# A mixer, memory and expert layer on one core: finer slots for the expert weights, one test of the overflow count, an earlier first product

## The chip, the cores and the metric

The kernel runs on one core of a Trainium2 chip. The metric is device time in microseconds: three runs of the kernel before gave 951.84, 952.05 and 953.39 us, median 952.05. Besides these runs one execution was profiled, and every duration below that is not one of the three comes from it.

## The reference, cut to what matters

One layer over 640 tokens (512 of a new stream, 8 x 16 of running streams), width 1024, all in fp32:

```python
h = rms_norm(x, norm_mix); z = h @ w_in                 # u, q, k, v
x = x + concat(rms(glu(gelu(ssm_scan(u)))), rms(band_attention(q, k, v))) @ w_out
x = x + memory_attend(x, mem_k, mem_v)                  # 4 heads, 256 memory tokens
xn = rms_norm(x, norm_ffn)
g = argmax(xn @ router_g)                               # 1 of 4 groups
e1, e2 = top_k((xn @ router_e)[g], 2)                   # 2 of its 8 experts
y = x + sum(w_e * (silu(xn @ wg[e]) * (xn @ wu[e])) @ wd[e] for e in (e1, e2))
```

There are 32 experts; each has a gate and an up matrix of 1024 x 256 and a down matrix of 256 x 1024, that is 3 MB in fp32, 96 MB in all. All of them are read.

## The kernel before, in words

Every engine has one program, and semaphores order them. TensorE's order of products is written out by hand (`pe_order`), the queue of loads on SyncE (SP) likewise.

**Start.** SP loads the column constants, the first 128 tokens of the transposed input, the first dense weight `W[0]` in two halves of 1 MB (L708, L709), then the other 512 tokens in one load (L710). VectorE (DVE) multiplies the first tile by the norm's gain (L1899), then all the others (L1902). TensorE (PE) makes the five products `u` (L892, 8 slices of the contraction for each tile of 128 tokens, two instructions for each slice). Its line L892 waits for the half of the weight, and before tile 1 for the scaling of all other tokens.

**Middle.** Further dense products (L862), the state-space scan, band attention, the memory's keys and values, and cross attention. The cached memory keys and values of the eight samples come through `load_mem_keys` (L814) and `load_mem_values` (L828), two samples at a time; the products that read the keys are at L1294, those that read the values at L1309.

**Experts.** Experts are ranked by how many tokens chose them, and are worked on in 17 blocks of 128 rows (`BLOCKS`, in the order `TURN`): a block holds one expert with 128 rows, two with 64, or four with 32. Experts 0 to 4 have a fixed place; the others are placed by a table that DVE writes at run time (L2506), and SP reads the number of the expert to load from it. Blocks 14 and 16, the last, hold four experts, block 15 one. For block k, PE turns the gathered rows (L545), makes the gate products and then the up products (both L551), turns the hidden rows (L557) and makes the down products (L563) in two halves. ACT takes tanh (L1673), copies the hidden rows (L1678) and the result (L1683); POOL gathers the rows of a later block (L1838) and scatters the result to a scratch in HBM (L1843). The last block's result is not scattered: products with one-hot matrices (L652) add it.

**The ring of weights.** An expert has one buffer of 2 MB for gate and up together and one of 1 MB for down; there are five of each (`RING`), 15 MB. `moe_loads` runs on SP:

```python
for k in range(NB_MAIN):
    following = [n + RING for n, _, _ in columns(k) if n + RING < NE]
    ...
    sp.wait_ge(moe["gu_half"], 2 * k + 2)     # both halves of block k are done
    ... load gate+up of each following place  # L527
    sp.wait_ge(moe["dn_half"], 2 * k + 2)
    ... load down of each following place     # L531
```

The first 11 MB are issued when the last cross-attention rows are turned (L508 to L510), the other 4 MB after the last output product (L515 to L517).

**Overflow.** If more tokens choose an expert than its rows hold, up to 14 overflow blocks (`NOV`) follow. PE, DVE, ACT and SP each run a loop of 14 passes with a test in it; POOL has 14 tests written out:

```python
nov = pe.value_load(ov_regs[0:1, NOV:NOV + 1], min_val=0, max_val=NOV)
with pe.Fori(0, NOV) as v:
    with pe.If(v < nov):
        ...
```

**End.** When all scatters have landed, POOL signals (L1868); SP reads the scratch back, 1 MB for each tile of 128 tokens (L851, three buffers); DVE adds the first expert's rows (L2651), ACT scales the second's (L1698), POOL adds those (L1872), DVE adds the one-hot products (L2659), and ACT stores the tile (L1701).

Of the kernel before, what the change touches and what calls it, by code (L numbers as in the profile page):

```python
# [18 lines left out]
ALU = mybir.AluOpType  # L19
# [3 lines left out]
P = 128  # L23
D = 1024
# [21 lines left out]
FF = 256  # L46
# [6 lines left out]
RING = 5  # L53
# [11 lines left out]
NFIX = 3  # L65
NONE = 4096.0
GU0_LOADS = -(-NE // RING)
# [122 lines left out]
W_LOADS = list(W_SLOT)  # L190

# [20 lines left out]
def program(nc, x_t, x_rows, mem_t, mem_rows, dense_w, exp_gu, exp_dn, ck_t, cv, cmk_t, cmv, cols, k_gain, mk_gain,  # L212
# [3 lines left out]
    with ctx:  # L216
# [86 lines left out]
        UT = at(R + 6656, G, NCH)  # L303
        BL = [at(R + 9216 + 1024 * i, HP, L, GC) for i in range(2)]
# [82 lines left out]
        sm_rows = [at(VR + MD * i, MD) for i in range(2)]  # L387
# [6 lines left out]
        def rt(*dims):  # L394
# [5 lines left out]
        gu_buf = [at(o, KT, 512) for o in (4096, QT, R, R + 15616, 0)]  # L400
        dn_buf = [at(o, 2, D) for o in (QT + 4096, R + 19712, R + 21760, 8192, 10240)]
# [6 lines left out]
        yg = [at(R, 2, D), at(R + 2 * D, 2, D), dn_buf[2]]  # L408
# [13 lines left out]
        names = ("xT_landed xT_rest_landed w0_half_landed x_landed consts_landed ssm_landed bias_moved consts_built x_squared rstd_x_ready hT_ready "  # L422
                 "qk_stats qk_factor qk_normed k_stored0 k_stored1 v_stored u_stored0 u_stored1 U_turned b_ready w_ready "
                 "kpad_ready kt_landed0 kt_landed1 state_ready gelu_sq gelu_step gelu_th "
                 "e_stored zero_set zero_landed glu_th "
                 "row_max p_normed diag_ready inv_ready qblk_ready kc0 kc1 vc0 vc1 "
                 "mem_landed mem_squared rstd_m_ready memT_ready mk_stats mk_factor mk_normed mk_stored memT_landed m_stored0 m_stored1 "
                 "sq_ready rstd_g_ready branch_scaled  rstd_1_ready  mq_normed "
                 "kc2 kc3 vc2 vc3 qblk2_ready "
                 "rstd_2_ready xn_ready xn_stored0 xn_stored1 logits_ready "  # L430
# [18 lines left out]
        def done(eng, key):  # L449
# [37 lines left out]
                     "gu_l0 gu_l1 gu_l2 gu_l3 gu_l4 dn_l0 dn_l1 dn_l2 dn_l3 dn_l4 yg_landed0 yg_landed1 yg_landed2 first_added second_scaled both_added oh_done all_stored "  # L487
# [14 lines left out]

        def moe_loads(sp):

            done(sp, ("smT", NB // 2 - 1))
            sp.wait_ge(S["mk_stored"], 16)
            for n in range(3):
                sp.dma_start(gu_buf[n], exp_gu[n]).then_inc(moe[f"gu_l{n}"], 16)  # L508
                sp.dma_start(dn_buf[n], exp_dn[n]).then_inc(moe[f"dn_l{n}"], 16)
            sp.dma_start(gu_buf[3], exp_gu[3]).then_inc(moe["gu_l3"], 16)  # L510

            done(sp, ("mo", 9))
            sp.wait_ge(S["xn_stored0"], 48)
            sp.wait_ge(S["xn_stored1"], 32)
            sp.dma_start(dn_buf[3], exp_dn[3]).then_inc(moe["dn_l3"], 16)  # L515
            sp.dma_start(gu_buf[4], exp_gu[4]).then_inc(moe["gu_l4"], 16)
            sp.dma_start(dn_buf[4], exp_dn[4]).then_inc(moe["dn_l4"], 16)  # L517


            sp.wait_ge(S["tables_ready"], 1)  # L520
            for k in range(NB_MAIN):
                following = [n + RING for n, _, _ in columns(k) if n + RING < NE]
                experts = [sp.value_load(place_expert[0:1, PLACES[n]:PLACES[n] + 1], min_val=0, max_val=NE - 1) for n in following]
                if following:
                    sp.wait_ge(moe["gu_half"], 2 * k + 2)
                for n, e in zip(following, experts):
                    sp.dma_start(gu_buf[n % RING], exp_gu[bass.ds(e, 1)].rearrange("e p k n -> (e p) k n")).then_inc(moe[f"gu_l{n % RING}"], 16)  # L527
                if following:
                    sp.wait_ge(moe["dn_half"], 2 * k + 2)
# [169 lines left out]
        def _(sp):  # L699
# [138 lines left out]
            for load, bs in ((load_mem_keys, (2, 3)), (load_mem_values, (1, 3, 2)), (load_mem_keys, (4, 5, 6, 7)),  # L838
                             (load_mem_values, (4, 5, 6, 7))):
                for b in bs:  # L840
                    load(b)
# [1901 lines left out]
```

## Time and profile before

| | |
|---|---|
| three runs, us | 951.84, 952.05, 953.39 (median 952.05) |
| profiled execution, us | 949.68 |
| its span, us | 947.9 |
| mean granted TensorE clock | 0.971 |
| PE busy | 867.5 us, 92% |
| weight loads (PEld) | 495.7 us, 52% |
| DVE, ACT, POOL busy | 42%, 22%, 17% |
| DMA packets | 43854, 218.61 MB, mean 231 GB/s |
| expert stage, 680 to 860 us | 383 to 427 GB/s in steps of 20 us |

The span is the time from the first to the last instruction; the execution's own time is 1.8 us longer, and it is 2.4 us below the median of the three runs. PE's busy share is high because almost everything is a product; time can only be won where PE stands still, or where it waits at a low clock. A gap has two sides: what ended it (the releaser that the views of waits name), and whether that releaser was itself late because it was started late or because what it runs on was full. The DMA share is a mean over 16 engines: a share of 1 says that all work, a lower one can mean that few do.

### The profile page before, as it was taken

To read this page: it belongs to the slowest core of one execution; us is meant where nothing else is said; L and a number is where in the kernel's file an instruction comes from. 1 tells how busy PE (TensorE), PEld (TensorE's weight loads), DVE (VectorE), ACT (ScalarE), POOL (GpSimd) and SP (SyncE) were. 2 spreads that over 40 slices of the span, in tenths; PEclk is the share of its full clock that TensorE was granted. 3 is DMA by queue.
4 is the path that set the end of the run, shared out by engine and by line. 5 is a ranking of instruction groups with operands and counts; after the bars stand their busy time and mean duration, and the time that the engine had idled before them with its cause. 6 is when DMAs were issued, how large, how long until landed. Compare 5 with 4: busy or idle time off the path is not lost.

```text
span 947.9 us, 13290 instructions
## 1 busy us (share of the span) xinstructions
PE 867.5 (92%) x4914; PEld 495.7 (52%) x4914; DVE 400.7 (42%) x1085; ACT 209.4 (22%) x503; POOL 165.0 (17%) x227
## 2 busy tenths in 40 slices
PE   5999999999999999899998999999899999982854
PEld 2444446555447554454544965557566556551521
DVE  1652388747457544454434432337841211110105
ACT  0321133221535233420111421121011111110102
POOL 0132310000126520231111200010111111110004
PEclk9999999999999999999999999999999999995987
DMA  9663042455770614751533063268899999998895
GB/s 350 270 139 72 34 121 84 165 211 152 282 306 1 267 61 153 276 179 59 212 129 133 2 226 130 112 246 352 344 418 408 393 422 424 424 422 343 330 373 199
DMA packets 43854, 218.61 MB, mean 231 GB/s; under 512 B 6925, under 2 KB 13589, under 8 KB 31296
## 3 DMA queue, kind: packets, MB, share of 16 engines
q1 hardware_dynamic: 33648, 188.56, 50.8%
q0 software_dynamic: 8128, 21.35, 7.1%
q10 hardware_dynamic: 2016, 7.86, 2.1%
q8 instruction: 40, 0.66, 0.3%
q14 instruction: 22, 0.18, 0.1%
HBM read 194.84 MB, written 27.68 MB: 235 GB/s over the span
## 4 chain that ended last, share of the span: by engine, by line
PE 83%; DMA 11%; DVE 2%; issue 1%; ACT 1%; POOL 1%; SPq 0%; ACTq 0%; POOLq 0%; DVEq 0%
PE banks L862 34%; PE banks L551 12%; PE banks L1241 7%; PE banks L563 5%; DMA arena<-in_exp_gu 5%; PE banks L892 3%; DMA arena<-in_ck_t 2%; PE banks L1222 2%; DMA arena<-in_x_t 1%; PE banks L545 1%; PE banks L1041 1%; DMA arena<-bias_scratch 1%; DMA arena<-xn_scratch,tok_idx 1%; PE banks L1030 1%; PE banks L1093 1%
## 5 line engine op out<-in xcount | busy, mean ns | idle before, releaser
L862 PE MATMUL banks<-arena 128*128 128x512 f32 (+1 forms) x816 | 352.2, 582 | 3.6 <-DVE arena L2310 3.0
L862 PEld LDWEIGHTS banks<-arena 128*128 128x128 f32 x816 | 151.7, 192 | 168.0 <-issue 162.3
L551 PE MATMUL banks<-arena 128*64 128x256 f32 (+2 forms) x1024 | 127.2, 404 | 29.2 <-DMA arena<-in_exp_gu 27.9
L551 PEld LDWEIGHTS banks<-arena 128*64 128x64 f32 (+2 forms) x1024 | 88.2, 147 | 72.3 <-issue 44.8
L1886 DVE TENSOR_TENSOR arena<-arena 128x16 f32<-128x16 f32 (+13 forms) x220 | 84.1, 382 | 85.9 <-ACT arena L1576 32.9
L563 PE MATMUL banks<-arena 128*64 128x512 f32 (+2 forms) x256 | 64.1, 613 | 8.3 <-ACT arena L1678 7.7
L1241 PE MATMUL banks<-arena 128*128 128x512 f32 x160 | 71.5, 597 | 0.0
L2619 DVE SCALAR_TENSOR_TENSOR arena<-arena,banks 128x256 f32<-128x256 f32 x17 | 7.1, 420 | 143.1 <-ACT arena L1673 143.1
L1717 POOL TENSOR_SCALAR arena<-arena 128x2 f32<-128x2 f32 (+5 forms) x35 | 7.7, 221 | 310.3 <-DVE arena L2082 116.7
L1843 POOL DMA_INDIRECT moe_scratch<-arena,out_idx x16 | 16.1, 1009 | 182.0 <-ACT arena L1683 182.0
L1241 PEld LDWEIGHTS banks<-arena 128*128 128x128 f32 x160 | 29.4, 190 | 33.7 <-issue 33.7
L892 PE MATMUL banks<-arena 128*128 128x512 f32 x80 | 36.8, 621 | 10.4 <-DMA arena<-in_dense_w 8.4
L563 PEld LDWEIGHTS banks<-arena 128*64 128x64 f32 (+2 forms) x256 | 20.8, 142 | 40.9 <-issue 29.4
L1486 ACT ACTIVATE arena<-banks,arena 128x128 f32<-128x128 f32 (+3 forms) x48 | 25.1, 525 | 54.5 <-DVE arena L2163 54.5
L1718 POOL TENSOR_TENSOR arena<-arena 128x2 f32<-128x2 f32 (+5 forms) x35 | 35.8, 1024 | 2.9
L2159 DVE TENSOR_REDUCE arena<-banks 128x1 f32<-128x256 f32 (+3 forms) x68 | 32.0, 471 | 8.0 <-PE banks L1294 5.2
L1683 ACT ACTIVATE arena<-banks 128x512 f32<-128x512 f32 x34 | 20.3, 597 | 55.8 <-PE banks L563 55.8
L892 PEld LDWEIGHTS banks<-arena 128*128 128x128 f32 x80 | 15.8, 200 | 30.6 <-issue 27.7
L1787 POOL TENSOR_SCALAR arena<-arena 128x128 f32<-128x128 f32 x32 | 19.8, 621 | 52.0 <-DVE arena L2174 32.2
L1503 ACT ACTIVATE arena<-banks 128x128 f32<-128x128 f32 (+3 forms) x48 | 20.0, 437 | 39.2 <-PE banks L1041 39.0
L2158 DVE TENSOR_TENSOR banks<-banks,arena 128x128 f32<-128x128 f32 (+1 forms) x48 | 17.2, 358 | 24.3 <-PE banks L1030 17.1
L1673 ACT ACTIVATE arena<-banks 128x256 f32<-128x256 f32 x17 | 6.5, 385 | 90.2 <-PE banks L551 90.2
(312 smaller groups left out, 988.6 us busy)
## 6 DMA issues: line engine op xcount, KB each, us to landing
arena<-in_exp_gu SPq DMA_DIRECT2D x32, 2048.0 KB, 17.3
arena<-in_exp_dn SPq DMA_DIRECT2D x32, 1024.0 KB, 21.9
arena<-in_dense_w SPq DMA_DIRECT2D x14, 2048.0 KB, 9.8
arena<-in_ck_t SPq DMA_DIRECT2D x8, 1024.0 KB, 7.3
arena<-in_cv SPq DMA_DIRECT2D x8, 1024.0 KB, 6.3
arena<-in_cmk_t SPq DMA_DIRECT2D x8, 1024.0 KB, 6.9
arena<-in_cmv SPq DMA_DIRECT2D x8, 1024.0 KB, 5.3
arena<-in_x_rows SPq DMA_DIRECT2D x2, 2560.0 KB, 14.0
```

Source lines behind the costliest of these rows:

```text
L551: last = nc.tensor.matmul(moe_bank(2 + half)[r0:r0 + n, 0:FF], x[:, k, r0:r0 + n], w[:, k, half * FF:(half + 1) * FF], start=(k == 0), sto ...
L563: last = nc.tensor.matmul(moe_bank(6 + c)[r0:r0 + n, :], ht[:, f, r0:r0 + n], w[:, f, c * 512:(c + 1) * 512], start=(f == 0), stop=(f == 1))
L862: last = nc.tensor.matmul(ps[:, 0:n], lhs(i), rhs(i), start=(i == 0), stop=(i == k - 1))
L892: last = nc.tensor.matmul(ps, hT[:, k, tok(t)], w[:, k, :], start=(k == 0), stop=(k == KT - 1))
L1241: last = nc.tensor.matmul(ps, oT[:, k, tok(i // 2)], wo2[:, k, :], start=(k == 0), stop=(k == KT - 1))
L1486: ins = A(Pb[i % 3][:, c0:c0 + n], bank(key)[:, 0:n], ACT.Exp, bias=smax[:, i % 4, 2:3], accum_out=ssum[:, i % 4, j:j + 1])
L1503: A(PT[unit % 4][:, first:first + tiles, :], src, ACT.Copy).then_inc(drained[kind], 1)
L1683: A(ye[k % 2][:, c * 512:(c + 1) * 512], moe_bank(6 + c), ACT.Copy).then_inc(moe["ye_ready"], 1)
L1718: g.tensor_tensor(dst, mean, minus_half[:, 0:n], ALU.pow).then_inc(signal, 1)
L1787: g.tensor_scalar(inv_diag[i % 4], ident, ssum[:, i % 4, 3:4], None, ALU.mult).then_inc(S["diag_ready"], 1)
L1886: link(v.tensor_tensor(o, a, b, op))
L2159: link(v.tensor_reduce(smax[:, i % 4, j:j + 1], ps[:, 0:n], AXX, ALU.max))
```

## The change: what it does

1. **Ring.** Gate, up and down of each expert are separate units of 1 MB (the inputs `exp_g` and `exp_u` replace `exp_gu`), in 15 slots. Units are loaded in the order of use (gates, ups, downs of block k, then block k + 1). Unit i goes to slot i modulo 15; its load waits for the part of the block that used the slot before: the gate half, the up half, or the down products.
2. **Prefetch.** The first 15 units are issued at five places of SP's queue instead of two: 3 before the memory keys of sample 4, 3 before the values of sample 6, 5 + 2 + 2 near the old places. The sample rows of cross attention (`sm_rows`) move to make room.
3. **Overflow.** The test `0 < nov` stands around the loop (around the 14 tests on POOL) instead of in it.
4. **First weight.** `W[0]` comes in three parts (2, 3, 3 of 8 slices); the input's second tile has a load of its own and is scaled by itself; the first tile is scaled in two halves; PE makes three products of a cleared tile before the first real one.
5. Semaphores of the same kind are merged (`rstd_ready`, `gelu_act`, `built`, `turned_in`), with the counts adjusted.

```diff
-RING = 5
+NSLOT = 15
+UNITS = [(part, n) for k in range(NB_MAIN) for part in "gud" for n in block_places(k)]
+USED_BY = [(part, k) for k in range(NB_MAIN) for part in "gud" for n in block_places(k)]
+W0_PARTS = [(0, 2), (2, 5), (5, 8)]
...
+        def unit_load(sp, i, e):
+            part, n = UNITS[i]
+            of = {"g": exp_g, "u": exp_u, "d": exp_dn}[part]
+            of = of[n] if e is None else of[bass.ds(e, 1)].rearrange("e p k n -> (e p) k n")
+            sp.dma_start(unit_buf(part, i % NSLOT), of).then_inc(moe[f"unit_l{i % NSLOT}"], 16)
+        def slot_free(sp, i):
+            part, k = USED_BY[i - NSLOT]
+            if part == "d":
+                sp.wait_ge(moe["dn_half"], 2 * k + 2)
+            else:
+                sp.wait_ge(moe["gu_half"], 2 * k + (1 if part == "g" else 2))
+        def first_units(sp, after):
+            if after == "queries":
+                sp.wait_ge(S["qblk2_ready"], 1)
+                sp.wait_ge(S["v_stored"], 16)
+                loads = range(0, 3)
+            elif after == "scores":
+                done(sp, ("mS", len(MEM_UNITS) + 3))
+                loads = range(3, 6)
+            elif after == "values":
+                done(sp, ("smPV", 3))
+                loads = range(6, 11)
+            elif after == "w_even":
+                done(sp, ("mo", 8))
+                loads = range(11, 13)
+            else:
+                done(sp, ("mo", 9))
+                loads = range(13, 15)
+            for i in loads:
+                unit_load(sp, i, None)
         def moe_loads(sp):
...
             sp.wait_ge(S["tables_ready"], 1)
+            i = NSLOT
+            for k in range(FIXED_BLOCKS, NB_MAIN):
+                places = block_places(k)
+                experts = {n: sp.value_load(place_expert[0:1, PLACES[n]:PLACES[n] + 1], min_val=0, max_val=NE - 1) for n in places}
+                while i < len(UNITS) and UNITS[i][1] in experts:
+                    slot_free(sp, i)
+                    unit_load(sp, i, experts[UNITS[i][1]])
+                    i += 1
...
-            with sp.Fori(0, NOV) as v:
-                with sp.If(v < nov):
+            with sp.If(0 < nov):
+                with sp.Fori(0, NOV) as v:
...
             def GU(k):
                 pe.wait_ge(moe["xgT_ready"], 2 * k + (2 if k else 1))
                 for n, _, _ in columns(k):
-                    pe.wait_ge(moe[f"gu_l{n % RING}"], 16 * (n // RING + 1))
+                    unit_landed(pe, "g", n)
...
+                for n, _, _ in columns(k):
+                    unit_landed(pe, "u", n)
+                gate_or_up(1, xgT[k % 2], cols, ups).then_inc(moe["gu_half"], 1)
...
-            sp.dma_start(wdense(0)[:, 0:2048], dense_w[0][:, 0:2048]).then_inc(S["w0_half_landed"], 16)
-            sp.dma_start(wdense(0)[:, 2048:4096], dense_w[0][:, 2048:4096]).then_inc(w_landed[0], 16)
-            sp.dma_start(hT[:, :, P:T], x_t[:, :, P:T]).then_inc(S["xT_rest_landed"], 16)
+            for (c0, c1), landed in zip(W0_PARTS, (S["w0_first_landed"], S["w0_second_landed"], w_landed[0])):
+                sp.dma_start(wdense(0)[:, 512 * c0:512 * c1], dense_w[0][:, 512 * c0:512 * c1]).then_inc(landed, 16)
+            sp.dma_start(hT[:, :, P:2 * P], x_t[:, :, P:2 * P]).then_inc(S["turned_in"], 16)
+            sp.dma_start(hT[:, :, 2 * P:T], x_t[:, :, 2 * P:T]).then_inc(S["xT_rest_landed"], 16)
...
+            first_units(sp, "queries")
+            for load, bs in ((load_mem_keys, (4, 5, 6, 7)), (load_mem_values, (4, 5))):
+                for b in bs:
+                    load(b)
+            first_units(sp, "scores")
+            for b in (6, 7):
+                load_mem_values(b)
...
+            pe.wait_ge(S["hT_ready"], 1)
+            for _ in range(3):
+                nc.tensor.matmul(banks[:, 7, :], idle[:, 0:P], idle, start=True, stop=True)
...
+                    if t == 0 and k % 4 == 0:
+                        pe.wait_ge(S["hT_ready"], 2 + k // 4)
+                    if t in (1, 2) and k == 0:
+                        pe.wait_ge(S["hT_ready"], 3 + t)
...
+            v.memset(idle, 0.0).then_inc(S["hT_ready"], 1)
+            scale_tile(0, 0, 4)
+            scale_tile(0, 4, KT)
+            dve.wait_ge(S["turned_in"], 16)
+            scale_tile(1, 0, KT)
...
+                    act.wait_ge(drained["mPV"], n)
```

## Rows read from the trace of the kernel before

**Rows 1.** Waits of TensorE: line, releaser, us in total, times, longest us
```profile
PE banks L551 <- DMA arena<-in_exp_gu: 27.9, 2, 21.4
PE banks L652 <- issue: 9.1, 1, 9.1
```

**Rows 2.** Windows: us, busy of PE, PEld, DVE, ACT, POOL; PEclk, DMA share, GB/s
```profile
856.00:860.00 4.00, 0.00 (x0) 0.00 (x0) 0.00 (x0) 0.00 (x0) 0.00 (x0) 0.50 1.01 428
868.00:872.00 4.00, 0.00 (x0) 0.00 (x0) 0.00 (x0) 0.00 (x0) 0.00 (x0) 0.50 0.68 287
872.00:881.60 9.60, 9.53 (x134) 5.62 (x135) 0.84 (x2) 0.38 (x1) 0.00 (x0) 0.80 0.27 113
```

**Rows 3.** Issues, us to landing, from windows 851.3:852, 881:881.6, 881.6:882.1 and 888.35:889
```profile
arena<-in_exp_dn SPq DMA_DIRECT2D x1, 1024.0 KB, 30.2
...
arena<-in_exp_gu SPq DMA_DIRECT2D x1, 2048.0 KB, 8.9
...
arena<-in_exp_gu SPq DMA_DIRECT2D x1, 2048.0 KB, 13.4
...
arena<-in_exp_dn SPq DMA_DIRECT2D x1, 1024.0 KB, 27.8
```

**Rows 4.** Timeline of SP's queue and the expert table: start, us, what
```profile
674.48 0.18 DVE L2506 CAST place_expert<-arena 128x32 int32<-128x32 f32 x1
...
676.24 0.88 SPq L527 DMA_DIRECT2D arena<-in_exp_gu  x2
...
850.87 0.85 SPq L531 DMA_DIRECT2D arena<-in_exp_dn  x2
881.24 2.44 SPq L527 DMA_DIRECT2D arena<-in_exp_gu  x4
886.59 2.07 SPq L531 DMA_DIRECT2D arena<-in_exp_dn  x4
```

**Rows 5.** Timeline of the end: start, us, what, idle before and its releaser
```profile
905.26 9.43 PE L551 MATMUL banks<-arena 128*32 128x256 f32 x128 [6.50 <-DMA arena<-in_exp_gu]
...
916.33 3.64 PE L563 MATMUL banks<-arena 128*32 128x512 f32 x32 [0.58 <-ACT arena L1678]
...
920.03 0.60 ACT L1683 ACTIVATE arena<-banks 128x512 f32<-128x512 f32 x1 [1.06 <-PE banks L563]
923.25 3.68 DVE L2651 SCALAR_TENSOR_TENSOR arena<-arena 128x1024 f32<-128x1024 f32 x3 [7.99 <-issue]
926.94 3.23 ACT L1698 ACTIVATE arena<-arena 128x1024 f32<-128x1024 f32 x3 [6.31 <-issue]
928.24 6.96 POOL L1872 TENSOR_TENSOR arena<-arena 128x1024 f32<-128x1024 f32 x3 [18.92 <-ACT arena L1698]
...
929.04 10.40 PE L652 MATMUL banks<-arena 128*128 128x512 f32 x18 [9.07 <-issue]
```

**Rows 6.** Timeline: memory keys of samples 4 to 7, and their first reader
```profile
555.55 9.73 SPq L814 DMA_DIRECT2D arena<-in_cmk_t  x4
...
571.63 1.93 PE L1294 MATMUL banks<-arena 128*32 128x256 f32 x32
```

**Rows 7.** Timeline of the start, and the window 25 to 180 us
```profile
5.77 1.23 DVE L1899 TENSOR_TENSOR arena<-arena 128x1024 f32<-128x1024 f32 x1 [5.77 <-DMA arena<-in_x_t]
...
8.38 9.05 PE L892 MATMUL banks<-arena 128*128 128x512 f32 x16 [8.38 <-DMA arena<-in_dense_w]
...
11.93 0.34 PEld L892 LDWEIGHTS banks<-arena 128*128 128x128 f32 x1 [0.52 <-issue]
...
12.98 0.19 PEld L892 LDWEIGHTS banks<-arena 128*128 128x128 f32 x1 [0.24 <-issue]
...
16.18 3.26 DVE L1902 TENSOR_SCALAR arena<-arena 128x512 f32<-128x512 f32 x8 [9.18 <-DMA arena<-in_x_t]
...
19.49 11.00 PE L892 MATMUL banks<-arena 128*128 128x512 f32 x25 [2.06 <-DVE arena L1904]
...
25.00:180.00 155.00, 155.00 (x610) 77.86 (x609) 92.41 (x274) 38.11 (x66) 30.56 (x37) 1.00 0.45 132
```

More of the change, by code:

```diff
@@ L65, with block_places @@
 NFIX = 3
+FIXED_BLOCKS = 3
 NONE = 4096.0
-GU0_LOADS = -(-NE // RING)
+FREE_SLOTS = (6, 7, 8)
+def block_places(k):
+    before = sum(len(BLOCKS[b]) for b in TURN[:k])
+    return range(before, before + len(BLOCKS[TURN[k]]))
+UNITS = [(part, n) for k in range(NB_MAIN) for part in "gud" for n in block_places(k)]
+UNIT = {unit: i for i, unit in enumerate(UNITS)}
+USED_BY = [(part, k) for k in range(NB_MAIN) for part in "gud" for n in block_places(k)]
 TWO_PI_HI = 6.28125
@@ L385, in mem_loads @@
             return (NB // 2 if b % 4 < 2 else 0) + b // 4 + 1
-        sm_rows = [at(VR + MD * i, MD) for i in range(2)]
+        sm_rows = [at(VR + 2048 + MD * i, MD) for i in range(2)]
         oT = hT
@@ L398, in rt, with unit_buf, unit_of @@
             return at(off, *dims)
-        gu_buf = [at(o, KT, 512) for o in (4096, QT, R, R + 15616, 0)]
-        dn_buf = [at(o, 2, D) for o in (QT + 4096, R + 19712, R + 21760, 8192, 10240)]
+        slot_at = (QT, QT + 2048, QT + 4096, 4096, 6144, R, R + 2048, R + 15616, R + 17664, R + 19712, R + 21760, 0, 2048, 8192, 10240)
+        def unit_buf(part, slot):
+            return at(slot_at[slot], 2, D) if part == "d" else at(slot_at[slot], KT, FF)
+        def unit_of(part, n):
+            return unit_buf(part, UNIT[part, n] % NSLOT)
         xg = [at(HT + 1024 * i, D) for i in range(2)]
@@ L407, in program @@
         ye = [at(R + 10240 + 1024 * i, D) for i in range(2)]
-        yg = [at(R, 2, D), at(R + 2 * D, 2, D), dn_buf[2]]
+        yg = [unit_buf("d", slot) for slot in FREE_SLOTS]
         last_hot = at(R + 23808, NT, P)
@@ L501, in program @@
         act_ssm, dve_ssm = sem("ssm_functions"), sem("ssm_arguments_and_bias")
-        def moe_loads(sp):
[L505 to L517, printed above, removed]
-            sp.wait_ge(S["tables_ready"], 1)
[L521 to L529, printed above, removed]
-                for n, e in zip(following, experts):
-                    sp.dma_start(dn_buf[n % RING], exp_dn[bass.ds(e, 1)].rearrange("e p k n -> (e p) k n")).then_inc(moe[f"dn_l{n % RING}"], 16)
@@ L1854, in _ @@
             nov = pool.value_load(ov_regs[0:1, NOV:NOV + 1], min_val=0, max_val=NOV)
-            for v in range(NOV):
-                with pool.If(v < nov):
+            with pool.If(0 < nov):
+                for v in range(NOV):
                     pool.wait_ge(moe["tx_done"], 2 * NB_MAIN + 2 * v)
```

151 lines of the change are left out of this document (80 added, 71 removed).

## The prediction

> **What bounds the kernel now.** I read the waits of TensorE first, then the end of the expert stage by windows, then DMA landings, then the tail and the start instruction by instruction. TensorE is busy for 92% of the span, so only its few gaps are for sale, and the list of waits names the two largest [rows 1]: 27.9 us in two waits for gate-and-up weights, 21.4 us the longer, and 9.1 us at the line of the last one-hot products, put down to nothing but "issue". Both lie at the end; a third gap is the start.
>
> Is that wait late issue or a full DMA system? In the windows [rows 2] the 16 engines are at a share of 1.01 while TensorE stands still (856 to 860 us), so issuing earlier would not have helped there. Then the share falls to 0.68 and to a mean of 0.27: some engines have run dry, others still work off their backlog. The last weight of the place before the final block, issued second at about 851.4 us, landed 30.2 us later, at 881.6 us [rows 3, 4]. The final block's weights were issued from 881.24 us, because the old ring hands out a place only when a whole expert of the four-expert block has been used [rows 4]. They landed at 890.1 and 895.2 us (first and second load, 8.9 and 13.4 us after issue), and the last at 916.1 us (27.8 us after about 888.3) [rows 3, 4]. So this final 12 MB stood behind an empty queue: of 10 MB after the first landing, 26.0 us, or **2.6 us per MB**, is transfer; the first 2 MB took 8.5 us from the previous landing where two such units are 5.2 us. Only 3.3 us of the big wait is a bubble; the rest is bandwidth.
>
> **The change, part by part.**
>
> **The ring.** Gate, up and down of an expert become three 1 MB units in 15 slots. The capacity stays 15 MB (before: five times 2 + 1 MB); the bytes stay the same; what changes is when a slot is given back: gate after its own half of the products, up after its half, down after its own. Loads go out in the order of use, and the final block's gate loads wait only for the gate products of the block two before it (the four-expert block k = 14). By landing rate: 27 MB of weights for k = 14 to 16 end the list; the final 12 MB cannot be waiting for a slot, since k = 14's gate weights land 12 + 3 + 8 = 23 MB, some 60 us, before the last one, and its products take under 10 us (both halves for the final block: 9.43 us, part of it at the low clock [rows 5]). So DMA never runs dry, the slowest engine goes on from 881.6 us, and the last weight lands at 881.6 + 12 x 2.6 = 912.8 us in place of 916.1: **3.3 us**. Bounds: nothing, if the rate per MB gets worse by the 3 us that were slack; and 11.6 us, if the lag between engines disappears, which I work out as a rival below. I take 3.3, since the engines that ran late carry the same weights plus the gathers and scatters, and those do not change.
>
> After the last landing TensorE does the down products of the final block, 3.64 us [rows 5], in both kernels (0.2 us after the last landing before). What else the final block needs (gate, up, turn) lies before that landing now; before, it lay there too, just (down started 0.2 us after the last landing). TensorE will idle in pieces of 3 to 8 us between units there. If the last products run at the low clock, up to 3.6 us more; I take nothing, as the up products end only some 4 us earlier, and keep 3.6 for the range.
>
> The first load of the ring: the table with the experts' places was written at 674.48 us, and the first load went out at 676.24 us, once both halves of block 0 were done [rows 4]. The new first load needs the gate half alone, done long before, so it gains between 0 and 1.6 us; the slowest engine starts by as much earlier. I take **0.7 us**.
>
> SyncE issues 81 loads in place of 54 behind the table. One costs it about 0.5 us (four in 2.07 us [rows 4]), 27 more over 200 us, on an engine that mostly waits: nothing. A load is queued behind the waits of the one before it, but order of use is order of release, so no other waits longer.
>
> **The prefetch.** Of the first 15 units three go out ahead of the memory keys of samples 4 to 7, three ahead of the values of 6 and 7, the rest near the old places. The keys are the close case: the old loads are issued from 555.55 us and the first product that reads them starts at 571.63 us [rows 6]. Three units and two keys are 5 MB, 13 us at 2.6, after up to one earlier value load: 568.5 to 571 us. Cost nothing, at most 2 us. The benefit is nothing either: block 0 did not wait for weights before.
>
> **Overflow count tested once.** In the trace no overflow block runs: after the final block the engines go on to the closing adds. The old code still goes 14 times through an empty loop on each engine, and that is the unexplained 9.1 us: TensorE ends the down products at 919.97 us and starts the one-hot products at 929.04. ScalarE's loop is from 920.63 to 926.94 us (6.3 us), VectorE's takes 8.0 us; then GpSimd can add at 928.24 us, and from there to the end is 19.7 us of adding, reloading and storing [rows 5]. Now: ScalarE reads the count once and jumps. Nearest rows: one pass of the old loop is 6.3/14 = 0.45 us; the whole loop is the other bound. I take 1.0 us. GpSimd starts 0.66 (ScalarE's copy) + 1.0 + 1.1 (one tile scaled, a third of 3.23 us) + 0.1 = 2.9 us after the down products, where it was 8.3 us: **5.4 us**. What is late next: the rows of the scratch. Their three 1 MB loads are issued behind the last weights and land 2.6, 5.2, 7.8 us after them; the adds want them 6.7, 9.0, 11.3 us after (0.2 + 3.64 + 2.9, then a third of 6.96 each), less VectorE's own add of 1.2 us before: covered by 2 us or more.
>
> **The start.** The first weight's half landed at 8.38 us and let TensorE start [rows 7]. Cut into 2, 3 and 3 of the 8 slices, the first 0.5 MB land half a MB earlier, at 7.1 us; the second part ends 0.25 MB past the old half, 9.0 us; the third 1 MB past it, 11.0 us. Three products of zeros, six instructions, run from about 1.2 us (an estimate: VectorE, whose first work was at 5.77 us [rows 7], clears a tile before; up to 2 us would fit). At the slow spacing of 0.86 us per instruction they end at 6.3 us. Before, the spacing fell from 0.86 to 0.43 us by 12.6 us, 4.2 us after the first product [rows 7], so it should fall inside the zeros; a pause of 2.1 us at 17.4 us did not bring the slow spacing back [rows 7], so neither should the 0.8 us until 7.1. The first tile's 16 instructions then take 6.9 us plus stalls of 0.2: it ends at 14.2 us (before: 17.4). Tile 1 has its own load now, behind the weight: 12.3 us, scaled in 1.2 us: 13.5 us; if its short rows halve the rate, 14.8. The rest landed at 16.18 us, is scaled in under 3.3 us and is wanted at 21.0: covered. Tile 1 starts at 14.2 instead of 19.49 us: **5.3 us**. If the zeros did not raise the clock, five instructions would cost 2.1 us of that. Behind it TensorE is busy for all of the 155 us from 25 to 180 us [rows 7]: no supplier is late there, and most of them work on its own products, so I let the 5.3 us move everything behind, the ring too.
>
> Merged semaphores, and the moved sample rows with their new wait for products long done, add no work: nothing.
>
> **Sum**: 5.3 + 0.7 + 3.3 + 5.4 = 14.7 us. The profiled execution has a span of 947.9 us and took 949.68; it would become 935.0. The median of the runs shown is 2.4 us above it (952.05), so the forecast is 952.05 - 14.7, **937.4 us**.
>
> **Rivals.**
>
> *The engines' lag goes.* The dry stretch [rows 2] adds up to 0.32 x 4 + 0.73 x 9.6 us, some 8.3 us of mean engine time. If the mean engine set the end, the last weight lands 8.3 us earlier: 929.1 us. For it: loads of 1 MB mix more finely with the gathers. Against: the lag grew under the same gathers and scatters, which stay. 0.15.
>
> *The start is given back*: a tile or a scaling comes late, or a later supplier does not follow: 942.7 us. For it, the first u results wait for GpSimd's stores of earlier ones. Against: no supplier was late in those 155 us [rows 7]. 0.11.
>
> *The jump costs what the loop cost.* A forward jump over the whole overflow code must find its target; if that takes as long as 14 empty passes, 5.4 us stay: 942.8 us. Rows: each old pass already jumped over the body, at 0.45 us on ScalarE, but close by. 0.09. The Trainium skill, "Runtime: NRT & Kernel Launch", Instruction fetch mechanics, says that a taken branch beyond the prefetched window waits for a fetch; no run here shows how far that window reaches.
>
> *Slower: smaller transfers.* All 81 ring loads are now 1 MB, with rows half as long for gate and up. If each costs 0.18 us more, the 14.7 us are gone, and beyond 0.2 us it is slower by what can be told; at 0.25 us, a tenth of the 2.6, the 81 loads cost 20.3 us: 957.7 us. Against: in the backlog, 2 MB loads landed 5.1 us apart (890.1, 895.2), and the whole tail with its four 1 MB loads ran at 2.6 per MB, so size made no difference [rows 3]. 0.04. The Trainium skill, "DMA: Bandwidth & Descriptors", Anatomy of one DMA, fits a fixed 2.0 us per transfer beside the bytes; if that were serial, 27 more transfers would be 54 us and the sum 991 us, and these landings disagree with it for a full queue.
>
> **How the numbers follow.** Forecast 0.58, rivals 0.15, 0.11, 0.09, 0.04, and 0.03 for anything else. The forecast's own range is 933 to 942 (DMA 0 to 5, low clock 3.6, jump 0.5). With the rivals on both sides 929 to 945. A measurement here can tell about 0.2% (1.9 us) from no change. Only the transfer rival and half of the rest reach that line: faster 0.94, same 0.02, slower 0.04.
>
> **What would show it.** Right: first L892 product of real data near 7.1 us with 0.43 us spacing and no gap before tile 1; DMA share near 1.0 until some 907 us in the new frame, weights' landings without a step before the final block; under 2 us between the down products and the one-hot products. Wrong: two waits for weights that together still exceed 20 us with idle DMA between; 1 MB landings spaced over 2.8 us; a wait at the sample scores; or one-hot products that still start 9 us late.

## The result, and the profile of the changed kernel

The changed kernel takes **945.59 us** (median; 941.21 to 945.87), the kernel before 951.65 us in the runs beside it: a ratio of 0.9931, with a 95% interval of 0.9912 to 0.995. A sixth run of the changed kernel took 4445.64 us, at full clock and without a known cause; the median counts it, the range and the ratio do not. The change is faster by 6.1 us where 14.7 were forecast, and the time is outside the forecast's range with rivals (929 to 945 us) by 0.6 us. The profiled execution has a span of 943.7 us (before 947.9), 4.2 us less. Stage by stage, those 4.2 us are made of 4.9 gained at the start, 6.3 lost in the middle, 2.1 gained in the ring, 1.6 lost in the last down products and 5.0 gained in the tail; the rows follow in that order.

The start (timeline of TensorE of the changed kernel: start, us, what, idle before and its releaser). It answers to [rows 7]:

```profile
1.50 5.49 PE L943 MATMUL banks<-arena 128*128 128x512 f32 x6 [1.50 <-DVE arena L1964]
7.57 22.73 PE L957 MATMUL banks<-arena 128*128 128x512 f32 x52 [0.58 <-DMA arena<-in_dense_w]
```

The real products start at 7.57 us and run without a gap through all tiles; the first turn of the normed queries comes at 62.76 us instead of 67.66, and this lead of 4.9 us is still whole at 245 us.

The middle, in windows (us, busy of PE, PEld, DVE, ACT, POOL, then PEclk, DMA share, GB/s), first the kernel before, then the changed one:

```profile
250.00:260.00 10.00, 8.26 (x29) 3.79 (x29) 6.46 (x25) 3.69 (x15) 4.48 (x7) 1.00 1.00 340
350.00:360.00 10.00, 7.45 (x79) 5.28 (x77) 4.60 (x12) 1.64 (x4) 0.42 (x2) 1.00 0.28 105
360.00:370.00 10.00, 10.00 (x46) 4.38 (x37) 4.87 (x15) 2.63 (x9) 1.55 (x3) 0.83 0.31 107
510.00:520.00 10.00, 5.51 (x26) 4.24 (x25) 6.24 (x20) 1.82 (x5) 2.10 (x4) 0.87 0.82 313
```

```profile
250.00:260.00 10.00, 8.36 (x31) 3.90 (x30) 5.53 (x26) 3.92 (x18) 3.00 (x5) 0.83 1.04 387
350.00:360.00 10.00, 7.45 (x69) 4.95 (x68) 5.14 (x15) 1.42 (x4) 1.97 (x4) 0.78 0.32 107
360.00:370.00 10.00, 10.00 (x40) 4.50 (x39) 4.09 (x16) 3.02 (x10) 0.00 (x0) 0.87 0.30 105
510.00:520.00 10.00, 5.51 (x24) 4.28 (x23) 6.82 (x22) 1.38 (x6) 2.11 (x4) 0.81 0.82 315
```

The column to read is PEclk. The pauses at 352 and 512 us are as long in both kernels (busy 7.45 of 10 us, 5.51 of 10 us). The one at 251 us (256 us before) is longer, because ScalarE's result comes later there; timeline of TensorE, first before, then changed:

```profile
256.05 0.30 PE L1041 MATMUL banks<-arena 128*128 128x128 f32 x1 [0.69 <-ACT arena L1486]
```

```profile
251.68 0.30 PE L1106 MATMUL banks<-arena 128*128 128x128 f32 x1 [1.22 <-ACT arena L1551]
```

Around and behind these pauses the changed kernel's clock stays on the lower of its two levels (1.2 GHz of 2.4) for longer. The lead shrinks from 4.9 us to 2.7 us at 341 us, 0.8 at 421 us, and the experts' first products start at 665.84 us where they started at 664.47: the lead has become a lag of 1.4 us. Of the 6.3 us lost, 0.5 is the longer pause at 251 us and 0.9 a wait for cached memory keys (in the list below); the rest goes with the clock.

The ring and the end. First the wait list of TensorE over the whole span (line, releaser, us in total, times, longest), against the 27.9 us of [rows 1]; then the timeline:

```profile
PE banks L600 <- DMA arena<-in_exp_u: 12.1, 2, 6.5
...
PE banks L600 <- DMA arena<-in_exp_g: 6.6, 2, 4.0
PE banks L612 <- DMA arena<-in_exp_dn: 6.5, 2, 3.8
...
PE banks L1359 <- DMA arena<-in_cmk_t: 0.9, 1, 0.9
```

```profile
675.86 0.18 DVE L2581 CAST place_expert<-arena 128x32 int32<-128x32 f32 x1
...
677.63 0.88 SPq L530 DMA_DIRECT2D arena<-in_exp_g  x2
...
905.57 5.15 PE L600 MATMUL banks<-arena 128*32 128x256 f32 x64 [5.63 <-DMA arena<-in_exp_u]
...
915.58 5.25 PE L612 MATMUL banks<-arena 128*32 128x512 f32 x32 [3.82 <-DMA arena<-in_exp_dn]
...
920.76 4.56 PE L704 MATMUL banks<-arena 128*128 128x512 f32 x10
...
921.83 3.23 ACT L1764 ACTIVATE arena<-arena 128x1024 f32<-128x1024 f32 x3 [0.34 <-issue]
...
923.13 7.81 POOL L1938 TENSOR_TENSOR arena<-arena 128x1024 f32<-128x1024 f32 x3 [20.40 <-ACT arena L1764]
```

The wait for weights is cut into six pieces and still comes to 25.2 us. The last down products now stand behind 3.8 us of idle time and take 5.25 us where they took 3.64 [rows 5]. Behind them the one-hot products follow at once (9.07 us before), and GpSimd starts its sums 2.3 us after the down products instead of 8.3: the tail is as forecast. The windows of the end show that the transfers no longer pause, first before, then changed:

```profile
860.00:880.00 20.00, 7.93 (x113) 4.59 (x117) 0.42 (x1) 0.38 (x1) 0.00 (x0) 0.60 0.65 271
...
910.00:916.00 6.00, 5.13 (x90) 2.89 (x82) 0.84 (x2) 0.60 (x2) 0.00 (x0) 1.00 1.00 412
```

```profile
860.00:880.00 20.00, 11.37 (x108) 5.69 (x109) 2.07 (x4) 1.26 (x3) 0.00 (x0) 0.83 1.01 418
890.00:900.00 10.00, 7.38 (x69) 3.88 (x67) 0.00 (x0) 1.20 (x3) 0.98 (x1) 0.83 0.89 367
900.00:910.00 10.00, 4.43 (x56) 2.58 (x60) 0.42 (x1) 0.38 (x1) 0.10 (x1) 0.83 0.86 342
910.00:916.00 6.00, 1.57 (x22) 0.59 (x17) 0.42 (x1) 0.38 (x1) 0.00 (x0) 0.96 0.66 272
```

The pause at 860 to 880 us is filled (share 0.65 to 1.01), and the same idle time has moved to the end, where the share now falls from 0.89 to 0.66 while the last weights are still on their way.

### The profile page after: what moved, and what is told of

It reads as the page before. It is cut to its first block, busy times and chain, and to the rows that moved or that the text cites. A ratio compares the mean times of both kernels' runs of the same rounds, so it can differ in the third digit from the quotient of the medians.

```text
span 943.7 us, 13122 instructions
## 1 busy us (share of the span) xinstructions
PE 879.1 (93%) x4920; PEld 500.3 (53%) x4920; DVE 402.9 (43%) x1088; ACT 209.4 (22%) x503; POOL 165.2 (18%) x227
## 4 chain that ended last, share of the span: by engine, by line
PE 81%; DMA 12%; DVE 2%; ACT 1%; SPq 1%; issue 1%; POOL 0%; POOLq 0%; DVEq 0%; ACTq 0%
PE banks L922 35%; PE banks L600 10%; PE banks L612 6%; DMA arena<-in_exp_dn 6%; PE banks L1306 6%; PE banks L957 4%; DMA arena<-in_ck_t 2%; DMA arena<-in_cmk_t 2%; PE banks L1287 2%; PE banks L1106 1%; DMA arena<-bias_scratch 1%; PE banks L594 1%; SPq L530 1%; PE banks L1095 1%; PE banks L1158 1%; PE banks L1049 1%
## 5 line engine op out<-in xcount | busy, mean ns | idle before, releaser
L922 PEld LDWEIGHTS banks<-arena 128*128 128x128 f32 x816 | 152.5, 193 | 169.3 <-issue 163.5
L1306 PE MATMUL banks<-arena 128*128 128x512 f32 x160 | 71.5, 597 | 0.0
L2694 DVE SCALAR_TENSOR_TENSOR arena<-arena,banks 128x256 f32<-128x256 f32 x17 | 7.2, 421 | 122.7 <-ACT arena L1739 122.7
L1306 PEld LDWEIGHTS banks<-arena 128*128 128x128 f32 x160 | 29.4, 190 | 33.7 <-issue 33.7
L957 PE MATMUL banks<-arena 128*128 128x512 f32 x80 | 34.8, 594 | 0.6 <-DMA arena<-in_dense_w 0.6
L2697 DVE SCALAR_TENSOR_TENSOR arena<-arena,banks 128x256 f32<-128x256 f32 x17 | 7.2, 422 | 57.9 <-PE banks L600 57.8
```

The costliest lines, as they stand in the source:

```text
L922: last = nc.tensor.matmul(ps[:, 0:n], lhs(i), rhs(i), start=(i == 0), stop=(i == k - 1))
L957: last = nc.tensor.matmul(ps, hT[:, k, tok(t)], w[:, k, :], start=(k == 0), stop=(k == KT - 1))
L1306: last = nc.tensor.matmul(ps, oT[:, k, tok(i // 2)], wo2[:, k, :], start=(k == 0), stop=(k == KT - 1))
```

## The experiments

**One part at a time.** Theory A said that the start's gain is real and lost to the low clock in the middle; B, that a supplier there does not follow; C, that the ring itself costs time. Three kernels take the change apart, a fourth keeps TensorE busy in the middle's pauses.

The kernel before with the new start alone:

```diff
+ for (c0, c1), landed in zip(W0_PARTS, (S["w0_first_landed"], S["w0_second_landed"], w_landed[0])):
+     sp.dma_start(wdense(0)[:, 512 * c0:512 * c1], dense_w[0][:, 512 * c0:512 * c1]).then_inc(landed, 16)
...
+ nc.tensor.matmul(banks[:, 7, :], idle[:, 0:P], idle, start=True, stop=True)
```

> The kernel before with the new start alone (first weight in three parts, token tile 1 loaded by itself, products of zeros). Theory A (the start's gain is real, and what is left of it by the end depends on how often TensorE falls to its low clock in the middle): the first product of the queries and keys comes about 4.9 us earlier than at 47.06 us, all the way to 250 us; the experts then start between 1.4 us later and 4.9 us earlier than at 664.47 us, whichever the low stretches of this run leave, and the time is 1 to 5 us under the kernel before. Rival B (a supplier in the middle that does not move with TensorE eats the gain whatever the clock does): the experts start within 0.5 us of 664.47 us although the low stretches are no longer than before's, and the time is within 1 us of the kernel before. Rival C (the early weight loads of the ring cost the middle its time): none of them is here, so the full 4.9 us reach the experts and the time is 4.5 to 5.5 us lower.

Measured: 946.88 us beside 951.52, ratio 0.9945 (0.9925 to 0.9965), 4.6 us less. Its experts start at 661.26 us, 3.2 us earlier. The start is worth most of its 5.3 us when it stands alone. B fails here; C, which wanted the full 4.9 us at the experts, does not fit either, though its 4.5 to 5.5 us of time do.

The kernel before with the overflow test alone (on all five engines):

```diff
- with pe.Fori(0, NOV) as v:
-     with pe.If(v < nov):
+ with pe.If(0 < nov):
+     with pe.Fori(0, NOV) as v:
```

> The kernel before with the overflow count tested once in front of each engine's loop, and nothing else. All theories: from the end of the last down products to the end of the span 27.9 us become 22.5 to 23.2 us; the time is 4.5 to 5.5 us lower. If the loops had lain beside something else that ends as late, less than 2 us.

Measured: 945.51 us, ratio 0.9934 (0.991 to 0.9959), 6.0 us less; from the last down products to the end 22.5 us. The end is as expected; the time is 0.5 us beyond the expected 4.5 to 5.5, well within its interval.

The changed kernel with the old start, so ring and test together:

```diff
- for (c0, c1), landed in zip(W0_PARTS, ...
+ sp.dma_start(wdense(0)[:, 0:2048], dense_w[0][:, 0:2048]).then_inc(S["w0_first_landed"], 16)
+ sp.dma_start(wdense(0)[:, 2048:4096], dense_w[0][:, 2048:4096]).then_inc(w_landed[0], 16)
```

> The changed kernel with the old start (first weight in halves, one load for the other four tiles, no products of zeros): ring and overflow test alone. Theory A: experts start at 664 to 667 us by the low stretches of the run, ring from first load to last landing 237 to 238.5 us, tail 23 us: the time is 4.5 to 7 us under the kernel before, so nearly what the whole change gave. Rival C (the early loads cost the middle its time): the experts start about 4.9 us later than in the changed kernel, at 670 to 671 us, and the time is within 1.5 us of the kernel before.

Measured: 947.47 us, ratio 0.9962 (0.9947 to 0.9978), 4.0 us less: less than the test alone gives, and under A's 4.5 to 7. That points at the ring, though not where C put it: the experts start at 666.41 us, 0.6 us after the changed kernel.

The changed kernel with thrown-away products in the middle's pauses:

```diff
+ def warm(ps, count, rhs):
+     for _ in range(count):
+         nc.tensor.matmul(ps, ones, rhs, start=True, stop=True)
...
+ warm(claim(pe, ("ss", 1)), 5, kT[:, 0, 0:512])
  pe.wait_ge(S["sq_ready"], 2 * NT - 1)
```

> The changed kernel with products of constants, thrown away, in TensorE's short waits of the middle: four before the first two turns of the prompt's scores (waits of 1.2 and 0.4 us at 251 us), five before the square sums (2.6 us at 352.5 us), nine before and after the last turn of the queries to the memory (1.5 and 3.0 us at 512 to 517 us). Each goes to a bank that the next product overwrites. Theory A (low clock): the granted clock stays at full speed from 250 to 530 us, where the changed kernel has 0.83, 0.78, 0.87, 0.81 and 0.85 in slices of 10 us; that takes out 17.1 us at half clock, some 8 us of TensorE's time, the experts start 5 to 8 us earlier than 665.84 us and the time is 4 to 8 us under the changed kernel (945.6 us), 10 to 14 us under the kernel before. Rival B (a supplier holds the middle back): the clock stays up, but the waits on transfers of cached keys grow by the same amount, and the time is within 1.5 us of the changed kernel.

Measured: 946.54 us, ratio 0.9949 (0.9929 to 0.997), no gain. The clock did stay up (1.00 in all five windows), yet the experts started at 666.57 us. The row of the fillers says why (timeline of TensorE):

```profile
250.25 2.74 PE L1105 MATMUL banks<-arena 128*128 128x512 f32 x6
```

Three products appear as six instructions, two passes each: every filler was twice as long as planned, and 2.74 us of them stood in a wait of 1.2. The waits for cached keys also rose, from 3.9 to 5.5 us, as B would have it. With fillers that overran every wait this run cannot tell A from B; the fillers come back below at the right size.

**What the ring does.** The second group asks whether the parts add up without the ring, what the ring does alone, whether the pause in the transfers was worth anything, and whether the 5.25 us are the price of standing still. Theory R: the ring gives nothing and costs one or two us. M: the middle gives the start back in any case. P: the forecast's own prices hold.

Start and test with the old ring, so both edits above on the kernel before:

```diff
+ nc.tensor.matmul(banks[:, 7, :], idle[:, 0:P], idle, start=True, stop=True)
...
+ with pe.If(0 < nov):
+     with pe.Fori(0, NOV) as v:
```

> The kernel before with the new start and the overflow test, and the old ring of five. Theory R (the ring of fifteen gives nothing and costs one or two us; the start and the test are worth their 5 and 6 us): alone they gave 4.6 and 6.0 us, so together 9.5 to 11.5 us under the kernel before, about 941 us: faster than the whole change. Rival M (the gains of start and end do not add, since the middle gives the start back): 5 to 7 us under the kernel before.

Measured: 940.42 us beside 950.25, ratio 0.9896 (0.9875 to 0.9916): 9.8 us less, near the sum of the two (10.6). R holds, M falls. Without the ring the change is better than with it.

The ring alone, that is the kernel of the old start with the old loops as well:

```diff
- with pe.If(0 < nov):
-     with pe.Fori(0, NOV) as v:
+ with pe.Fori(0, NOV) as v:
+     with pe.If(v < nov):
```

> The changed kernel with the old start and the old overflow loops: the ring of fifteen slots, with its early loads and its units of 1 MB, alone. Theory R: 0 to 3 us slower than the kernel before: the first load of the ring to the last weights 237 to 238.5 us, then last down products of 5.1 to 5.3 us where the old ring has 3.64. Rival P (the forecast's price: 0.7 for the first load and 3.3 for the bubble): 3 to 4 us faster. Rival M: no change within 1 us.

Measured: 951.82 us, ratio 1.0019 (1.0005 to 1.0033): the ring is **slower by 1.6 us**, within R's 0 to 3; P falls. Timeline of TensorE at its end:

```profile
916.17 5.34 PE L612 MATMUL banks<-arena 128*32 128x512 f32 x32 [3.63 <-DMA arena<-in_exp_dn]
929.15 8.39 PE L704 MATMUL banks<-arena 128*128 128x512 f32 x14 [7.65 <-issue]
```

5.34 us for the last products, behind a wait for their weights, and the old 7.65 us of empty loop passes.

The pause put back: before the first unit of the last block SP waits until all others have landed.

```diff
+ if k == NB_MAIN - 1:
+     for slot in range(NSLOT):
+         sp.wait_ge(moe[f"unit_l{slot}"], 16 * len(range(slot, i, NSLOT)))
```

> The changed kernel with one wait added: SP issues the twelve units of the last block only when every earlier unit has landed, so that the pause in the transfers, which the old ring had at 860 to 885 us, is back. Theory R (the pause cost only the engines that were ahead; the last landing is set by the transfer engine that is furthest behind, and it has next to no pause): the sixteen parts of the last units land within 4 us of each other where the changed kernel has 20, transfers run at a share of 1.0 to the end, the last down products start 0 to 4 us later than in the changed kernel against the cast of the expert numbers (239.7 us after it), and the time is within 4 us of the changed kernel's 945.6 us. Rival P (a pause costs its length times the share that stands idle, 9 us as in the old ring or more): 8 us or more later.

Measured: 943.38 us, ratio 0.9929 (0.991 to 0.9947), the changed kernel's own ratio. Windows of its end, and its last down products:

```profile
900.00:910.00 10.00, 5.81 (x66) 3.05 (x66) 0.42 (x1) 0.15 (x1) 0.00 (x0) 0.66 1.01 424
910.00:916.00 6.00, 2.53 (x16) 0.98 (x20) 0.20 (x1) 0.23 (x1) 0.00 (x0) 0.81 1.01 406
```

```profile
913.47 5.34 PE L615 MATMUL banks<-arena 128*32 128x512 f32 x32 [3.65 <-DMA arena<-in_exp_dn]
```

The share is 1.01 to the end again, and the last products start 242.3 us after the cast of the expert numbers instead of 239.7: the pause costs 2.6 us of ring time, not the 8 us or more of P. The trace records the landing of each of a load's sixteen parts. Read from those records, in the changed kernel the first and the last part of the very last unit land at 895.0 and 915.3 us, 20 us apart, and so for every unit since about 850 us (18 to 21 us); before, they were 16.0 us apart at 881.6 us and 3.1 us at 916.1, behind the pause; here 2.3 us. At the slowest part the units come every 2.5 us with a lag of 20 us and without one. So the transfer engine that is furthest behind sets the end; the pause only let the others stand still early rather than late. The Trainium skill ("DMA: Bandwidth & Descriptors", Why a DMA increments its semaphore by 16 and not by 1) says that a load's engines finish independently and that only the full count means it has landed; these records agree, with up to 20 us between the first and the last.

Six products of constants in the wait for the last down weights:

```diff
  pe.wait_ge(moe["hT_ready"], k + 1)
+ if k == NB_MAIN - 1:
+     pe.wait_ge(moe["ye_ready"], 2 * k - 1)
+     for _ in range(6):
+         nc.tensor.matmul(moe_bank(6)[:, 0:256], ones, hT_b[k % 2]..., start=True, stop=True)
```

> The changed kernel with six products of constants (256 columns each, thrown away) in TensorE's wait for the last down weights, 912 to 915.6 us. Theory (the last down products take 5.25 us instead of 3.64 because TensorE stood still before them and got its low clock): the granted clock stays 1.00 from 912 us on, the last down products take 3.6 to 3.8 us, and the time is 1 to 2 us under the changed kernel. Rival: the fillers change nothing, 5.1 to 5.3 us again; or they start at the low clock and end after the weights land, and cost 1 to 2 us.

Measured: 941.31 us, ratio 0.9908 (0.9889 to 0.9927): 1.1 to 2.2 us under the changed kernel by its two ratios (0.992 below, 0.9931 above), which lies inside the intervals. Timeline of TensorE:

```profile
909.69 2.86 PE L658 MATMUL banks<-arena 128*128 128x256 f32 x12 [0.47 <-ACT arena L1748]
912.85 3.64 PE L612 MATMUL banks<-arena 128*32 128x512 f32 x32 [0.30 <-DMA arena<-in_exp_dn]
```

3.64 us again, at a granted clock of 1.00 where the changed kernel's profile has 0.50 from 916 to 918 us: the 1.6 us were the lower clock behind the wait.

**The middle, at the right size.** The last group runs the changed kernel again, with no edit, beside the kernels that are compared with it.

> The changed kernel once more, so that the three beside it are compared on the same chip, and to see how far its own runs differ. Three programs that are the same up to the experts (this one, the one with the pause put back, the one with the last wait filled) started them at 665.8, 661.2 and 663.2 us in their profiles. If chance in the clock of the middle makes that difference, this run starts them anywhere from 660.5 to 666.5 us, and its runs spread over 3 us or more around 943 to 945 us. If something fixed holds the changed kernel back, it is 665.8 us again within 0.5.

Measured: 942.99 us beside 950.68, ratio 0.992 (0.9898 to 0.9942), runs from 941.08 to 946.04. Its experts start at 662.12 us, 3.7 us earlier than in the first profile of the same program. So 3.7 of the 6.3 us lost in the middle of that profile differ from one execution of the same program to the next.

Fillers of two sizes (512 and 256 columns), each of the waits at 251, 352 and 512 to 515 us filled but for 0.2 to 0.4 us:

```diff
+ warm(claim(pe, ("ss", 1)), [512, 512, 256], kT[:, 0, 0:512])
  pe.wait_ge(S["sq_ready"], 2 * NT - 1)
...
+ warm(claim(pe, ("mS", 2)), [512, 512, 512], mkT[:, 0:2, :]...)
```

> The changed kernel with the products of constants in the middle's waits, cut to size: a float32 product of 512 columns takes two passes of 0.43 us, and so the first try overran every wait by 1 to 2 us. Now 1.3 us of them in the waits of 1.6 us at 251 us, 2.2 us in the wait of 2.6 us at 352 us, 1.3 in 1.5 us at 512 us and 2.6 in 3.0 us at 514 us. Theory A (low clock): the clock stays at 1.00 from 250 to 530 us, the experts start at 657 to 660 us, and the time is 2 to 6 us under the changed kernel of the same call, with less spread. Rival B (the cached keys' transfers hold the sample blocks back): waits on their keys rise from 3.9 us to 5 us or more, and the experts start at 661 us or later, the time within 1.5 us of the changed kernel.

Measured: **937.74 us**, ratio 0.9865 (0.984 to 0.989), 5.3 us under the changed kernel beside it. The same windows as above, and the wait for the cached keys:

```profile
250.00:260.00 10.00, 10.00 (x40) 4.71 (x39) 6.99 (x33) 4.37 (x20) 3.64 (x6) 1.00 1.02 378
350.00:360.00 10.00, 9.78 (x59) 5.01 (x59) 6.54 (x19) 1.96 (x7) 1.97 (x4) 1.00 0.51 199
360.00:370.00 10.00, 10.00 (x92) 5.14 (x85) 4.87 (x15) 3.31 (x12) 0.00 (x0) 1.00 0.26 81
510.00:520.00 10.00, 9.23 (x59) 7.56 (x58) 5.75 (x25) 4.30 (x17) 2.68 (x5) 1.00 0.32 115
```

```profile
PE banks L1121 <- DMA arena<-in_ck_t: 3.7, 2, 2.2
```

Full clock in all these windows, the experts at 656.84 us, the keys' wait about as before (3.5 us before, 3.9 changed). On the new ring Theory A holds and B falls. The Trainium skill ("TensorE: Matmul & The Clock Gate", Loop structure matters more than you think) warns that products behind a long wait for data run cold; the trace agrees, and shows it for waits of 1.2 to 3.0 us too.

The same, and the filler of the last wait:

```diff
+ if k == NB_MAIN - 1:
+     pe.wait_ge(moe["ye_ready"], 2 * k - 1)
+     for _ in range(6):
+         nc.tensor.matmul(moe_bank(6)[:, 0:256], ones, hT_b[k % 2]..., start=True, stop=True)
```

> The last kernel and six products of constants in the wait for the last down weights, which alone brought 2 us. Theory: both add: 4 to 8 us under the changed kernel of the same call, 936 to 939 us. If only the end counts, 2 us under it.

Measured: 938.60 us, ratio 0.9867 (0.9841 to 0.9893), runs from 934.80 to 941.99: not told apart from the last. In the profiled execution the last down products are back at 3.64 us, but the start is 1.7 us later: the clock, granted at 0.70 from 10 to 12 us, fell once more behind the zeros, which ended 2.0 us before the first weights.

The fillers of the middle on the old ring with start and test:

```diff
+ warm(claim(pe, ("ss", 1)), [512, 512, 256], kT[:, 0, 0:512])
  pe.wait_ge(S["sq_ready"], 2 * NT - 1)
...
```

> The kernel before with the new start, the overflow test and the old ring of five (940.4 us alone), and the same products of constants in the middle's waits. Theory A: 2 to 5 us less, 936 to 938 us. Its last down products wait for no weights, so that nothing is to be filled there. Rival B: no change within 1.5 us.

Measured: 939.53 us, ratio 0.9885 (0.986 to 0.991). Without the fillers this kernel had 940.42 us and 0.9896 (0.9875 to 0.9916): 0.9 us by the medians, short of Theory A's 2 to 5, within B's 1.5, and too little to be told from nothing. B's cause, longer waits for keys, is not what the profile shows (3.9 us, 3.8 without the fillers). It shows a low clock behind a wait that no filler covers; timeline and window of TensorE:

```profile
390.93 1.93 PE L1064 MATMUL banks<-arena 128*32 128x512 f32 x8 [2.33 <-DMA arena<-in_ck_t]
```

```profile
390.00:400.00 10.00, 9.07 (x78) 4.39 (x82) 2.69 (x10) 2.62 (x9) 9.15 (x9) 0.83 0.53 202
```

On the new ring with the middle alone filled the same wait was 2.2 us long and the clock 1.00; with the last wait filled too, the clock was 0.83 from 370 to 380 us, behind another wait for keys. So at the waits that no filler covers the low clock still comes and goes, and what the fillers are worth on the old ring is open. Its last down products did wait for weights, 2.1 us, and ran in 3.64 us all the same.

Between new ring and old, both with a warm middle, the runs show no difference. All three kernels with fillers have lower medians than the kernel before and the changed one. The whole intervals of the two with the new ring lie below the changed kernel's (0.9898 to 0.9942), that of the third overlaps it; the one with the middle alone filled has the lowest median.

## Why the prediction was wrong, point by point

The largest error is the ring's. It was forecast at 4.0 us (0.7 for its first load, 3.3 for the final weights), with its effect on the last down products and on the cached memory keys at nothing; alone it measured 1.6 us slower. The second step that failed is that the start's lead would pass through the middle whole: the sum has no term for TensorE's clock there. The overflow test and the size of the start were right.

- **The start, 5.3 us.** 4.9 us at 245 us, first product at 7.57 us instead of the forecast 7.1, no gap before tile 1: right in mechanism and size. On the clock it is worth 4.6 us alone.
- **"I let the 5.3 us move everything behind, the ring too."** This step failed in the profiled pair. Its evidence was one busy stretch up to 180 us; the pauses of 1.2 to 3.0 us from 251 to 517 us were never looked at. The rival "the start is given back" was near in size, but for the most part not in cause: suppliers that did not follow make up 1.4 us (ScalarE 0.5, memory keys 0.9). The rest is TensorE's clock, which fell behind pauses that both kernels have and stayed low longer in this execution than in the one before; on the new ring, filling those pauses takes the loss out. Why the clock falls for longer in one execution than in the next stays open; three programs and four profiles that are alike up to the experts started them at 661.2 to 665.8 us.
- **First load of the ring, 0.7 us: nothing.** It goes out 1.77 us after the cast in the changed kernel and 1.76 us before. The gate products were not what it waited for; SyncE reading the expert numbers, which comes between in both, is the likely rest (argued from the rows, not tried).
- **The final weights, 3.3 us: mis-sized, and given back.** The mechanism held (the engine furthest behind sets the end), and the pause is worth 2.6 us when it is put back, 0.7 less than forecast. Measured from the cast to the last down products, five profiles with the old ring took 240.2 to 242.6 us (mean 241.4), eight with the new one 239.6 to 240.1 (mean 239.8; the kernel with the pause is left out): 1.6 us gained.
- **The last down products: "I take nothing".** This zero was the wrong end of its bounds of 0 and 3.6: 1.6 us, which eats the ring's gain, and 2.6 us (6.27 instead of 3.64) in the two profiles that filled the middle and not this wait. In the old ring at most 2.1 us of waiting stood ahead of these products, and they took 3.64 us in all five profiles; in the new one TensorE stands still 3.8 us for the last unit.
- **The early loads: "cost nothing, at most 2 us".** 0.6 to 0.9 us at the first reader of these memory keys [rows 6], in six of nine profiles with early loads (not where the middle is filled; five name the keys' transfer, one names ScalarE), and in none of the five without. That this wait comes from the early loads is argued from this count; they were not moved by themselves. With that the ring stands at 1.6 - 1.6 - 0.8, or 0.8 us slower; alone it measured 1.6 us slower, with 0.5 to 3.1 inside the interval.
- **The overflow test, 5.4 us.** 5.0 us in the profile, 6.0 us on the clock: right. The jump is not what the loop was; ScalarE waits 0.34 us where it waited 6.31 [rows 5].
- **The other rivals.** The lag between the engines did not go (20 us at the end), and smaller transfers cost nothing that shows: at the slowest part 1 MB units land every 2.5 us, and two 2 MB loads before landed 5.1 us apart. Two of the prediction's signs of being wrong did come, a wait at the sample scores and waits for weights of over 20 us, at a transfer share of 0.86 from 900 us where about 1.0 was forecast until 907.
- **The sum.** 4.6 (start) + 6.0 (test) - 1.6 (ring) makes 9.0 us; two measurements of the whole gave 6.1 and 7.7, and runs of the changed kernel that lie 5 us apart leave room for the rest. Of the forecast's 14.7, the ring's 4.0 that turned into -1.6 are the largest single error.

## What to carry to other kernels

A pause in the transfers is worth only what the engine furthest behind loses in it: look at the landings, not at the mean share, before paying for a finer ring. A smaller wait is still a wait: cutting one of 21 us into pieces put a pause in front of the last products and made them slower. And a lead gained early has to pass every short pause behind it; there, products of constants sized to end before the wait does kept the clock up in the waits that they filled. On the new ring they were worth 5.3 us, as much as a restructured start; on the old one the gain was 0.9 us, not told from nothing.

## What was not expected of the hardware

- Under a queue that never runs dry, the sixteen parts of a 1 MB load drift apart, from 4 us at 707 us to 20 us at 860 us, and then stay there; the lag falls to 2 us behind a pause. The drift is spread over all parts, not over one or two late ones. The trace does not name the engines, and sending less to the late ones was not tried.
- SP needed 8.96 us to issue four gate loads whose slots were free (859.67 us), where with the pause put back four took 2.07 us. The transfers' share was 1.01 from 860 to 880 us all the same, so no cost of it shows.
- The granted clock from 250 to 260 us was 0.83 in the changed kernel's first profile, where the pause of TensorE there was 1.22 us, and 1.00 in the nine other profiles without fillers, where it was 0.50 to 0.95 us. At 352 us the pause is 2.5 us in all ten, and yet there are two outcomes: the clocks of the slices 350 to 360 and 360 to 370 us add up to 1.83 in seven profiles and to 1.65 or 1.66 in three.
